# A two-block transformer: the experts' gate at the rows' drain, and one stage for combining, final norm and the next norm

## What was changed

In the experts' loop ScalarE no longer copies the result out of PSUM: VectorE multiplies it by the gate row on the way to `ye`, at the end of its step, and ScalarE waits for that before it issues the store. The stage "combine" now also does the final norm and the second block's first norm, block by block: gathered rows are weighed and added with two instructions, and squares and roots on ScalarE, scaling on VectorE and transposes on TensorE follow for each block. The gain of the second norm is applied as a row before the transposes, not as a column after them. Feeding of the second block's weights begins in this stage, once two of the four blocks are gathered, and its first chunk is rounded and split at the stage's end. The stages "final_norm" and "norm_ab" are gone.

```diff
-                def output(b, done):
-                    act.wait_ge(used, done)
-                    act.wait_ge(stored, b * 16 + 16)
-                    nc.scalar.copy(ye[:], PS[:, 5:7, :].rearrange("p a n -> p (a n)")).then_inc(ye_free, 1)
+                def output(b):
                     act.wait_ge(ye_free, b + 2)
                     act.dma_start(rows[bass.ds(b * P, P), :], ye[:]).then_inc(stored, 16)
...
+                def gate(b, done):
+                    v.wait_ge(used, done)
+                    v.wait_ge(stored, b * 16 + 16)
+                    nc.vector.tensor_tensor(ye[:], PS[:, 5:7, :].rearrange("p a n -> p (a n)"), core.gates[:, 1, :], ALU.mult).then_inc(ye_free, 1)
...
                         low_part(2, 2, i * 6 + 13)
+                    gate(i, i * 6 + 12)
 
                 with v.Fori(0, m) as i:
                     step(i, False)
                 step(m, True)
                 low_hidden(m + 2)
+                gate(m + 1, m * 6 + 14)
 
...
+            xn = s.sb("normed", [P, 2, D])
+            rows_g = s.sb("gain_rows", [P, 2, D])
+            junk = s.sb("squares", [P, D])
+            eps, ss, rt = s.sb("eps", [P, 1]), s.sb("sum_squares", [P, 2, TB]), s.sb("roots", [P, 2, TB])
             got = [core.ctx.enter_context(nc.semaphore(f"combine_got_{b}")) for b in range(TB)]
-            chain_v = s.sem("chain_v")
+            loaded, constant, weighed, summed_up, squared, rooted_f, rooted_n = (
+                s.sem(x) for x in ("loaded", "constant", "weighed", "summed_up", "squared", "rooted_f", "rooted_n"))
+            inverted, finished, normed, turned, made_hi, made = (
+                s.sem(x) for x in ("inverted", "finished", "normed", "turned", "made_hi", "made"))
+            def features(x, b):
+                return x[:, :, b * P:(b + 1) * P]
+            def block_bank(b):
+                return PS[:, 2 * b:2 * b + 2, :].rearrange("p a (k n) -> p (a k) n", n=P)
+            @s.block.sync
+            def _(sp):
+                sp.dma_start(rows_g[:, 0, :], t["g_final"].partition_broadcast(P)).then_inc(loaded, 16)
+                sp.dma_start(rows_g[:, 1, :], t["norm_mix_2"][0].partition_broadcast(P)).then_inc(loaded, 16)
+                sp.wait_ge(got[1], 32)
+                w.feed(sp, first + RING)
 
             @s.block.gpsimd
             def _(pool):
@@ -1780,16 +1805,101 @@
                                                 in_offset=bass.IndirectOffsetOnAxis(ap=place_i[:, c, b:b + 1], axis=0),
                                                 ).then_inc(got[b], 16)
 
+            @s.block.tensor
+            def _(pe):
+                for b in range(TB):
+                    pe.wait_ge(normed, b + 1)
+                    for k in range(KT):
+                        mm = nc.tensor.transpose(block_bank(b)[:, k, :], xn[:, b % 2, k * P:(k + 1) * P], core.ident)
+                    mm.then_inc(turned, 1)
+            @s.block.scalar
+            def _(act):
+                def root(i, b, ready, rooted, count):
+                    act.wait_ge(ready, b + 1)
+                    if count > 1:
+                        act.wait_ge(squared, count - 1)
+                    nc.scalar.activation(junk[:], core.x[:, b, :], ACT.Square, accum_out=ss[:, i, b:b + 1]).then_inc(squared, 1)
+                    act.wait_ge(squared, count)
+                    nc.scalar.activation(rt[:, i, b:b + 1], ss[:, i, b:b + 1], ACT.Sqrt, bias=eps[:], scale=1.0 / D).then_inc(rooted, 1)
+                def high(b):
+                    act.wait_ge(turned, b + 1)
+                    nc.scalar.copy(features(core.hT_hi, b), block_bank(b)).then_inc(made_hi, 1)
+                act.wait_ge(constant, 1)
+                root(0, 0, summed_up, rooted_f, 1)
+                root(0, 1, summed_up, rooted_f, 2)
+                root(1, 0, finished, rooted_n, 3)
+                root(1, 1, finished, rooted_n, 4)
+                root(0, 2, summed_up, rooted_f, 5)
+                high(0)
+                root(0, 3, summed_up, rooted_f, 6)
+                high(1)
+                root(1, 2, finished, rooted_n, 7)
+                root(1, 3, finished, rooted_n, 8)
+                w.round(act, first + 1)
+                high(2)
+                high(3)
             @s.block.vector
             def _(v):
-                link = Chain(v, chain_v)
-                for b in range(TB):
+                nc.vector.memset(eps[:], EPS).then_inc(constant, 1)
+                def weigh(b):
                     v.wait_ge(got[b], 32)
-                    a, c = tk[:, 0, b, :], tk[:, 1, b, :]
-                    link(nc.vector.tensor_scalar(a, a, wk[:, 0, b:b + 1], None, ALU.mult))
-                    link(nc.vector.scalar_tensor_tensor(a, c, wk[:, 1, b:b + 1], a, ALU.mult, ALU.add))
-                    link(nc.vector.tensor_tensor(a, a, core.gates[:, 1, :], ALU.mult))
-                    link(nc.vector.tensor_tensor(core.x[:, b, :], core.x[:, b, :], a, ALU.add))
+                    a = tk[:, 0, b, :]
+                    nc.vector.scalar_tensor_tensor(a, a, wk[:, 0, b:b + 1], core.x[:, b, :], ALU.mult, ALU.add).then_inc(weighed, 1)
+                def sum_up(b):
+                    v.wait_ge(weighed, b + 1)
+                    nc.vector.scalar_tensor_tensor(core.x[:, b, :], tk[:, 1, b, :], wk[:, 1, b:b + 1], tk[:, 0, b, :], ALU.mult,
+                                                   ALU.add).then_inc(summed_up, 1)
+                def scale(i, b, rooted, dst, sem, count):
+                    v.wait_ge(rooted, b + 1)
+                    nc.vector.reciprocal(rt[:, i, b:b + 1], rt[:, i, b:b + 1]).then_inc(inverted, 1)
+                    v.wait_ge(inverted, count)
+                    nc.vector.scalar_tensor_tensor(dst, core.x[:, b, :], rt[:, i, b:b + 1], rows_g[:, i, :], ALU.mult, ALU.mult).then_inc(sem, 1)
+                def finish(b, count):
+                    if b == 0:
+                        v.wait_ge(loaded, 32)
+                    scale(0, b, rooted_f, core.x[:, b, :], finished, count)
+                def norm(b, count):
+                    if b >= 2:
+                        v.wait_ge(turned, b - 1)
+                    scale(1, b, rooted_n, xn[:, b % 2, :], normed, count)
+                def low(b):
+                    v.wait_ge(made_hi, b + 1)
+                    nc.vector.tensor_tensor(features(core.hT_lo, b), block_bank(b), features(core.hT_hi, b).bitcast(F32),
+                                            ALU.subtract).then_inc(made, 1)
+                weigh(0)
+                sum_up(0)
+                weigh(1)
+                sum_up(1)
+                finish(0, 1)
+                weigh(2)
+                finish(1, 2)
+                norm(0, 3)
+                sum_up(2)
+                norm(1, 4)
+                weigh(3)
+                low(0)
+                sum_up(3)
+                finish(2, 5)
+                low(1)
+                finish(3, 6)
+                norm(2, 7)
+                norm(3, 8)
+                low(2)
+                low(3)
+                w.leave(v, first + 1)
...
-def final_norm(core):
...
-            for b in range(TB):
-                nc.scalar.activation(sq[:, b, :], core.x[:, b, :], ACT.Square, accum_out=ss[:, b:b + 1]).then_inc(summed, 1)
...
-            for b in range(TB):
-                link(nc.vector.scalar_tensor_tensor(core.x[:, b, :], core.x[:, b, :], rt[:, b:b + 1], g[:], ALU.mult, ALU.mult))
...
-        norm_turn(core, "norm_ab", core.x, core.hT_pair, core.cols[:, core.MIX[0], :], scratch=y, upto=chunks[0][0] + RING)
         project(core, "ab_in", [dict(chunks=c, tiles=[CK, CK], act=all_tokens(core), nb=TB, cols=cols,
...
-        mixture_of_experts(core)
-        final_norm(core)
-        second_block(core, out[0])
+        planned = plan_second_block(core)
+        mixture_of_experts(core, planned[0][0][0][0])
+        second_block(core, planned, out[0])
```

More of the change, by code:

```diff
@@ L1498, in expert_chunk, with mixture_of_experts @@
     return src.rearrange("e (k p) n -> p (e k) n", p=P)[:, :, (c % 2) * BANK:(c % 2 + 1) * BANK]
-def mixture_of_experts(core):
+def mixture_of_experts(core, first):
     nc, t, w, PS = core.nc, core.t, core.weights, core.PS
@@ L1707, in step @@
                         high_part(1, 1, i * 16 + 48, i * 6 + 11)
-                    output(i, i * 6 + 12)
+                    output(i)
                 with act.Fori(0, m) as i:
@@ L1713, in _ @@
                 high_hidden(m + 2)
-                output(m + 1, m * 6 + 14)
+                output(m + 1)
                 act.wait_ge(stored, m * 16 + 48)
@@ L1984, in plan_second_block, with second_block @@
     return [attention, mem0, ffn0, [heads_toks[:4], heads_toks[4:], columns(t["hgrn_w_out_2"][0], BANK, BANK)], memory(1), ffn(1)]
-def second_block(core, out):
+def second_block(core, planned, out):
     t = core.t
-    attention, mem0, ffn0, hgrn_, mem1, ffn1 = plan_second_block(core)
+    attention, mem0, ffn0, hgrn_, mem1, ffn1 = planned
```

## What the kernel has to compute

```python
def hier_moe(h, ...):                      # gates: two non-zero weights per token
    for e in range(N_EXPERTS):
        he = jax.nn.silu(t @ w_gate[e]) * (t @ w_up[e])
        y = y + gates[:, e:e + 1] * (he @ w_down[e])
    return y

x = x + gt2 * hier_moe(h2, ...)            # gt2: one row of 1024, the same for all tokens
x = rmsnorm(x, g_final)                    # end of the first block
h = rms_norm(x, norm_mix[0])               # start of the second block
x = x + swa_sb_mixer(h, positions, ab_w_in[0], ...)   # its first product is h @ ab_w_in
```

## Baseline

| | before |
|---|---|
| median of three executions | 3031.03 us (3025.85 to 3032.35) |
| profiled execution, its own time | 3032.28 us |
| span of the profiled execution | 3030.5 us |
| busy over the span | TensorE 84%, VectorE 49%, ScalarE 36% |
| stretch 860 to 900 us (experts) | TensorE busy 39.20 of 40 us at granted clock 1.00, VectorE 34.41, ScalarE 30.25; 394 GB/s |
| stretch 975 to 1006 us (combine) | TensorE 0.23 of 31 us, VectorE 17.58 |
| stretch 1006 to 1018.6 us (final norm) | TensorE 0, VectorE 5.85 of 12.6 us |
| stretch 1018.6 to 1036 us (norm_ab, start of ab_in) | TensorE 7.53 of 17.4 us |
| mean of one weight chunk's high part on ScalarE, low part on VectorE (experts) | 1907 ns, 2290 ns |
| mean of the low part of the tokens of a block (VectorE) | 1217 ns |

### Profiler output for the unedited kernel

The page is one execution under the profiler, slowest core; times in us unless marked ns, Lnnn a source line. Parts: engine busy times, 40 slices in busy tenths (PEclk is TensorE's granted clock), DMA queues, the critical chain, the costliest instruction groups (busy, mean ns, idle before and its releaser), DMA issues. The chain is left out here.

```text
span 3030.5 us, 30589 instructions
## 1 busy us (share of the span) xinstructions
PE 2547.1 (84%) x11785; PEld 2049.6 (68%) x11785; DVE 1475.8 (49%) x1867; ACT 1092.4 (36%) x1416; POOL 201.1 (7%) x221
## 2 busy tenths in 40 slices
PE   5798997749998494878778999989988695899989
PEld 2564776648776383657567887778778574688877
DVE  1307665348886426464333555131268633455522
ACT  2212443137775224353333444132233323334421
POOL 0003000010000100000000000003046200000000
PEclk8899987869999696979989999999977798899999
DMA  5137522259997232201202333223210030233322
GB/s 196 56 100 268 185 74 67 87 196 386 392 392 287 101 109 67 89 17 49 101 7 71 97 98 91 87 81 98 83 45 1 22 111 18 64 84 97 91 77 97
DMA packets 252053, 351.39 MB, mean 116 GB/s; under 512 B 14736, under 2 KB 126104, under 8 KB 251416
## 3 DMA queue, kind: packets, MB, share of 16 engines
q1 hardware_dynamic: 240592, 320.21, 31.3%
q10 hardware_dynamic: 7752, 16.89, 1.5%
q0 software_dynamic: 3584, 12.58, 1.1%
HBM read 312.94 MB, written 36.71 MB: 115 GB/s over the span
## 5 line engine op out<-in xcount | busy, mean ns | idle before, releaser
L147 DVE TENSOR_TENSOR weight_slots_rounded<-weight_slots,weight_slots_rounded 128x2048 fp32r<-128x2048 f32 (+1 forms) x136 | 304.2, 2244 | 687.0 <-ACT weight_slots_rounded L137 687.0
L137 ACT CAST weight_slots_rounded<-weight_slots 128x2048 fp32r<-128x2048 f32 (+1 forms) x146 | 272.0, 1872 | 744.1 <-DMA weight_slots<-in_ffn_w_down 175.7
L383 PE MATMUL psum<-weight_slots_rounded,features_high_rounded 128*128 128x512 f32 (+1 forms) x1504 | 468.5, 394 | 50.4 <-PEq L192 39.7
L2492 PE MATMUL psum<-features_high_rounded,weight_slots_rounded 128*128 128x512 f32 x1408 | 437.2, 392 | 1.5 <-PEq L192 1.5
L383 PEld LDWEIGHTS psum<-weight_slots_rounded,features_high_rounded 128*128 128x128 f32 x1504 | 287.7, 194 | 111.1 <-issue 52.7
L2492 PEld LDWEIGHTS psum<-features_high_rounded,weight_slots_rounded 128*128 128x128 f32 x1408 | 266.4, 189 | 57.5 <-issue 2.0
L383 PE MATMUL psum<-weight_slots_rounded,features_low_rounded 128*128 128x512 f32 (+1 forms) x752 | 294.8, 392 | 0.0
L2492 PE MATMUL psum<-features_low_rounded,weight_slots_rounded 128*128 128x512 f32 x704 | 275.5, 391 | 0.0
L1724 DVE TENSOR_TENSOR weight_slots_rounded<-weight_slots,experts_weights_high 128x2048 fp32r<-128x2048 f32 x102 | 232.3, 2290 | 55.3 <-ACT experts_weights_high L1657 54.2
L1657 ACT CAST experts_weights_high<-weight_slots 128x2048 fp32r<-128x2048 f32 x102 | 194.2, 1907 | 84.9 <-DMA weight_slots<-in_w_gate 25.4
L383 PE MATMUL psum<-weight_slots_rounded,ffn_hidden_high 128*128 128x512 f32 x640 | 205.4, 403 | 19.3 <-PEq L192 19.3
(11 more groups left out here) (597 smaller groups left out, 4129.5 us busy)
## 6 DMA issues: line engine op xcount, KB each, us to landing
weight_slots<-in_ffn_w_up SPq DMA_DIRECT2D x88, 512.0 KB, 4.9
weight_slots<-in_w_gate SPq DMA_DIRECT2D x34, 1024.0 KB, 9.7
weight_slots<-in_w_up SPq DMA_DIRECT2D x34, 1024.0 KB, 9.7
weight_slots<-in_w_down SPq DMA_DIRECT2D x34, 1024.0 KB, 8.7
weight_slots<-in_w_ada SPq DMA_DIRECT2D x24, 1024.0 KB, 14.7
weight_slots<-in_ffn_w_down SPq DMA_DIRECT2D x20, 1024.0 KB, 5.0
weight_slots<-in_xa_w_kv SPq DMA_DIRECT2D x16, 1024.0 KB, 5.2
weight_slots<-in_hgrn_w_in SPq DMA_DIRECT2D x16, 1024.0 KB, 5.2
```

The lines of the kernel that those rows point to most:

```text
L137: self.nc.scalar.copy(self.hi(n, shape), self.raw(n, shape)).then_inc(self.rounded, 1)
L147: eng.tensor_tensor(self.lo(n, shape), self.raw(n, shape), self.hi(n, shape).bitcast(F32), ALU.subtract).then_inc(self.split, 1)
L383: mm = nc.tensor.matmul(core.PS[:, 4 * half + b, 0:cols], a, wt, start=k == 0 and i == 0, stop=k == last_k and i == 2)
L2492: mm = nc.tensor.matmul(bank(m, g), wt, a[:, k, :], start=k == 0 and x == 0, stop=k == KT - 1 and x == 2)
```

## Forecast, written ahead of the run

The prediction took a ring closed by ScalarE's wait for VectorE's drain, about 20.5 us against 18.7 us, to set the loop's step. It summed 3031 + 27 + 2 - 11 = 3049 us, 8 times in 10 between 3028 and 3074 us.

## Measured

Change in run time: +0.81%.

| | before | after |
|---|---|---|
| median | 3030.49 us (3025.85 to 3032.35, 4 executions) | 3054.61 us (3052.95 to 3055.99, 4 executions) |
| profiled execution, its own time and its span | 3032.28 us, 3030.5 us | 3052.95 us, 3051.1 us |
| one step of the experts' loop, store to store | 17.98, 18.07 and 18.23 us in the first three of 14 steps, 18.70 to 18.74 us in the others | 20.49 to 20.58 us in 11 of 14 steps, 22.06 to 22.10 us in three |
| last matmul of the experts starts at | 974.83 us | 1007.88 us |
| first matmul of the projection starts at | 1033.62 us | 1053.57 us |

The kernel is slower, by less than one per cent but clear of the spread: the ratio is 1.0081, with a 95% interval of 1.0068 to 1.0093. (The median before has one execution more here than in the table ahead of the prediction.)

The account below looks back on a forecast made before the run.

Parts of the forecast that it names:

- The ring's length: Experts' loop: ScalarE's wait for VectorE's drain closes a ring of dependent work, about 20.5 us a step against 18.7 us.
- ScalarE would sit still: Experts' loop: ScalarE, with the copy ready at 855.4, idles until VectorE's drain is done at 859.1.
- The loop's total: Experts' loop: 27 us more over some 15 steps, and about 2 us more in the last block.
- this possibility: Experts' loop: each step's new pause may be followed by slower matmuls, adding up to 25 us.
- The tail: Stages behind the experts' loop: the projection starts at about 1022 instead of 1033.6 us, saving about 11 us.
- The way to the other side: Loop: weight transfers (394 GB/s) set the pace, delays are made up, only the tail counts: 3019 us; chance of faster 0.14.
- The sum: Whole kernel: 3031 + 27 (loop) + 2 (last block) - 11 (tail) = 3049 us.

## Looking back

### Why the prediction was right, and what it left out

**Main cause.** In the changed loop ScalarE waits for VectorE's drain ahead of rounding the next block's hidden values and the fourth chunk of weights. That joins the drain, both roundings, the fourth chunk's split and products, the down product and the third chunk's rounding and split into one ring, which takes 20.5 us; the transfers had set 18.7 us. With ScalarE's store moved behind those two roundings, and nothing else altered, the kernel took 3019.29 us instead of 3054.61 us, with a step of 18.73 us. With VectorE's drain moved ahead of the third chunk's split instead, it took 3021.14 us. Both leave VectorE's work as it is, so its load of 1.2 us more per step is not what cost the time: VectorE was busy 33.27 of 40 us in the slow loop and 36.25 of 40 us in the one with the store moved. With the ring open the whole change is a gain of 12 us against the 3031.22 us of the kernel before.

**The ring's length: right.** The prediction added single durations from the trace of before to about 20.5 us. The trace after has 20.49 to 20.58 us in 11 of 14 steps. It also foresaw that ScalarE would sit still: 4.32 us in each step.

**The loop's total: too small, by the clock and by the first steps.** It foretold 27 us for some 15 steps and 2 us for the last block. Over the 14 store-to-store steps that can be compared the trace has 292.07 us against 260.12 us, 31.95 us more; the last block costs 1.8 us more, and the loop begins 0.7 us earlier, in all 33.05 us. Of the 31.95 us, 14 steps at 1.82 us (20.53 against 18.71 us) make 25.4 us. Another 4.7 us are from three steps of 22.06 to 22.10 us, 1.55 us each above the others, in which TensorE's granted clock fell after its new pause. The prediction named this possibility with up to 25 us and left it out of the likeliest case; it happened in three steps, not in all. The last 1.9 us are from the first three steps before the change, which took 17.98 to 18.23 us, before the transfers began to set the pace; the prediction took 18.7 us for every step.

**The tail: right, a little undersized.** It foretold a gain of 11 us, from a joint stage of about 34 us between VectorE's first instruction and the projection, where before there were 45.7 us. The trace has 32.4 us (1053.57 - 1021.21), and 13.1 us less between the experts' last matmul and the projection. With the new tail alone, the multiplication by the gate row left out, the kernel took 3017.44 us against 3031.22 us. The tail's gain is not all the work of the joint stage: with the old tail and only the four multiplications taken out of it, 3.2 us were saved.

**The way to the other side: did not happen.** It held that transfers would go on setting the pace, by running far enough ahead. With the ring closed they fell from 392 to 359 GB/s (820 to 860 us), and a chunk of down weights landed 5.1 us after its issue instead of 8.7 us (medians). The queue waited for TensorE to free a slot for up to 6.4 us at a time, against 2.5 us before. With the changed loop alone, on the old tail, the kernel took 3060.98 us. Once the ring is opened the transfers do set the pace, at 392 GB/s and 18.7 us a step.

**The sum.** 3049 us was foretold and 3054.61 us measured, inside the range. The two traces account for 20.6 us, their difference in span: 33.05 - 13.1 us, and 0.65 us after the projection's start. The medians differ by 24.1 us; the profiled executions lie 1.8 us above the median before and 1.7 us below it after. Where those 3.5 us of spread come from was not followed; how many steps lose the clock in an execution is one candidate, argued only (the two traces with the changed loop have three such steps each).

### What to carry to other kernels

When an operation moves to another engine, look at the instruction that now waits for it, and at what stands behind that instruction in its engine's list: here a store that nobody needed soon held up two roundings that everybody needed. Add up the ring that the new wait closes, with durations from the trace, and compare it with the step that the busiest resource sets; a wait that stays below it is free (with the drain moved forward, 2.2 us in each step cost nothing), and one that goes above it costs the whole difference in each step. A store that waits for another engine belongs behind the work that the issuing engine can do already; here that was worth 35 us.

### What the runs showed of the hardware

TensorE's clock does not answer equal pauses equally. In the changed loop each step has a pause of 2.1 to 2.3 us before the fourth chunk's products. These two are of neighbouring steps; the second number is the duration of the first matmul behind the pause, and what stands in brackets is the pause.

```profile
882.70 0.80 PE L1595 MATMUL psum<-experts_weights_high,perts_tokens_turned_high 128*128 128x512 f32 x1 [2.28 <-DVE weight_slots_rounded L1721]
...
904.76 0.50 PE L1595 MATMUL psum<-experts_weights_high,perts_tokens_turned_high 128*128 128x512 f32 x1 [2.27 <-DVE weight_slots_rounded L1721]
```

And the granted clock behind each of them (the number before the DMA share):

```profile
882.70:887.00 4.30, 4.30 (x12) 3.47 (x13) 4.30 (x2) 1.70 (x1) 0.00 (x0) 0.62 1.03 393
904.70:909.00 4.30, 4.24 (x23) 3.59 (x24) 4.30 (x3) 2.93 (x2) 0.00 (x0) 1.00 1.05 402
```

After one pause the mean granted clock was 0.62, between the levels of 1.2 and 2.4 GHz, and 12 matmuls fell into 4.3 us; after the other it stayed at 1.00, and there were 23. The slowed step before that one shows that the clock need not fall at once. Its pause of 2.27 us ended at 860.62; for 1.5 us more matmuls took 0.39 to 0.50 us, and then 0.62 us and over:

```profile
862.11 0.62 PE L1595 MATMUL psum<-experts_weights_high,perts_tokens_turned_high 128*128 128x512 f32 x1
```

With the store moved back the loop has no such pause, and no step of it was slowed.

The Trainium skill, page "TensorE: Matmul & The Clock Gate", section "What's actually happening", says that the gate's window runs freely and does not reset when a kernel starts. If so, the same pause may or may not lower the clock, and the trace is in line with that: three steps of 14 were slowed.

In the last block the pause is longer, 4.19 us, and the clock behind it was at its lower level for 5.1 us. Before the change the pause there was 2.61 us, and the granted clock behind it, from 968 to 971 us, was 0.50 too.

```profile
999.90:1005.00 5.10, 5.06 (x12) 4.05 (x13) 0.00 (x0) 0.00 (x0) 0.00 (x0) 0.50 0.07 27
```
